# State-space powers stored sixteen times over, reloaded as a plain transfer of 128 rows

## The diff under test

`coef` loses its axis h, which held every value twice. The scratch gets 16 copies where it had 2 (and grows from 256 KB to 2 MB); each of eight stores, one per t and g, reads 32 partitions and writes each row of 512 bytes 16 times. The reload was 16 rows of 16 KB, each read 8 times over; it is now 128 different rows of 16 KB. Its destination and its size are the same.

```diff
-        coef = part(rest, 27136, 512).rearrange("p (g h r s) -> p g h r s", g=2, h=2, r=2)
+        coef = part(rest, 27136, 256).rearrange("p (g r s) -> p g r s", g=2, r=2)
...
             act.wait_ge(S["coef_ready"], 1)
             for t in range(CH):
-                act.dma_start(a["coef_rows"][t].rearrange("g h k n -> k (g h) n"),
-                              coef[32 * t:32 * t + 32].rearrange("p g h r s -> p (g h) (r s)")).then_inc(S["coef_stored"], 16)
+                for g in range(2):
+                    act.dma_start(a["coef_rows"][t, g].rearrange("c k n -> k c n"),
+                                  coef[32 * t:32 * t + 32, g].rearrange("k r s -> k (r s)").unsqueeze(1).to_broadcast([NDK, 16, P])
+                                  ).then_inc(S["coef_stored"], 16)
             for i in range(2):
                 act.wait_ge(S["uT_done"], i + 1)
                 copy(uT[:, 2 * i:2 * i + 2, :], banks[4 + i][:, :].rearrange("p (m t) -> p m t", m=2)).then_inc(S["uT_copy"], 1)
                 if i == 0:
-                    act.wait_ge(S["coef_stored"], 16 * CH)
-                    back = a["coef_rows"].rearrange("t g h k n -> (t g h) (k n)").unsqueeze(1).to_broadcast([4 * CH, 8, 4096])
-                    act.dma_start(XW_flat, back).then_inc(S["coef_back"], 16)
+                    act.wait_ge(S["coef_stored"], 16 * 2 * CH)
+                    act.dma_start(XW_flat, a["coef_rows"].rearrange("t g c k n -> (t g c) (k n)")).then_inc(S["coef_back"], 16)
...
-            halves = lambda r: r.rearrange("p (g s) -> p g s", g=2).unsqueeze(2).to_broadcast([P, 2, 2, HD])
-            V.tensor_tensor(coef[:, :, :, 0, :], halves(c1), halves(c2), ALU.subtract)
-            link(V.tensor_tensor(coef[:, :, :, 1, :], halves(c3), halves(c4), ALU.add))
+            halves = lambda r: r.rearrange("p (g s) -> p g s", g=2)
+            V.tensor_tensor(coef[:, :, 0, :], halves(c1), halves(c2), ALU.subtract)
+            link(V.tensor_tensor(coef[:, :, 1, :], halves(c3), halves(c4), ALU.add))
...
-    aps["coef_rows"] = nc.dram_tensor("coef_rows", [CH, 2, 2, NDK, P], F32, kind="Internal").ap()
+    aps["coef_rows"] = nc.dram_tensor("coef_rows", [CH, 2, 16, NDK, P], F32, kind="Internal").ap()
```

## The program it belongs to

```
for direction in range(2):
    dt = exp(log_dt);  mag = exp(lr * dt)
    ab_re, ab_im = mag * cos(li * dt), mag * sin(li * dt)
    f = ((ab - 1) / lambda)                      # complex
    bu = einsum('bsgc,gpc->bsgp', u, b)          # complex, 16 channels per group
    x = f * bu
    s = associative_scan(s * ab + x)             # over the sequence
    y += einsum('bsgp,gcp->bsgc', s, c)          # real part
```

## Where the time went without the edit

| What | Value |
|---|---|
| median of 3 runs | 1225.62 us |
| the profiled execution: its own time, its span | 1228.32 us, 1226.4 us |
| PE, DVE, ACT busy over the span | 94%, 35%, 17% |
| coef store, 4 transfers of 64 KB, issued from 20.6 to 22.0 us | last one landed at 30.06 us |
| reload of 2048 KB, issue to landing | 17.9 us |
| DVE at L790, idle until the reload landed | 2.9 us |
| two operations that write coef (L760, L761), 128x256 each | 0.42 us each |
| one over 128x128 just before them (L758) | 0.28 us |
| mean DMA rate from 35 to 45 us | 222 and 205 GB/s (5 us stretches) |
| DMA rate in the expert stage | 428 GB/s |
| TensorE's granted clock, 30 to 35 us, 50 to 60 us | 0.76, 0.82 |

### Profiler output for the unedited kernel

One profiled execution on the slowest core, in us unless ns is written; L12 is line 12 of the kernel. 1 busy time (PEld: TensorE's weight loads), 2 busy tenths in 40 slices (PEclk: granted clock), 3 DMA queues, 4 the chain that ended last, 5 costly groups with the idle time before them and its releaser, 6 DMA issues.

```text
span 1226.4 us, 14781 instructions
## 1 busy us (share of the span) xinstructions
PE 1151.3 (94%) x5808; PEld 538.9 (44%) x5808; DVE 427.4 (35%) x826; ACT 213.7 (17%) x393; POOL 54.7 (4%) x70
## 2 busy tenths in 40 slices
PE   5899998998999999998989999989898999999896
PEld 5456887844434434333334333434333333333332
DVE  7869864444222222223222222222222222222222
ACT  3413444302111111111111111111110111111111
POOL 3830000001000000000000000000000000000000
PEclk9899999999999999999999999999999999999999
DMA  9833132667999999999999999999999999999993
GB/s 349 260 101 140 70 137 95 246 265 284 428 427 428 429 428 430 428 428 428 428 429 429 428 428 429 428 428 429 429 429 429 428 430 429 428 428 428 429 428 131
DMA packets 48148, 444.52 MB, mean 362 GB/s; under 512 B 7792, under 2 KB 9968, under 8 KB 23184
## 3 DMA queue, kind: packets, MB, share of 16 engines
q1 hardware_dynamic: 47392, 441.65, 86.5%
q10 hardware_dynamic: 720, 2.36, 0.8%
HBM read 442.68 MB, written 1.31 MB: 362 GB/s over the span
## 4 chain that ended last, share of the span: by engine, by line
PE 57%; DMA 37%; DVE 3%; ACT 1%; issue 0%; SPq 0%; ACTq 0%; DVEq 0%
DMA ring<-w_gate_up 23%; PE bank L1412 23%; DMA rest<-w_gate_up 12%; PE bank L1428 9%; PE bank L1262 5%; PE bank L1231 3%; PE bank L1378 3%; PE bank L1385 3%; PE bank L1311 2%; PE bank L1419 2%; DMA ring<-coef_rows 1%; PE bank L1305 1%; PE bank L1218 1%; PE bank L1252 1%; PE bank L1187 1%; PE bank L1282 1%
## 5 line engine op out<-in xcount | busy, mean ns | idle before, releaser
L1412 PE MATMUL bank<-ring,rest 128*64 128x512 f32 x1536 | 354.4, 601 | 18.1 <-DMA ring<-w_gate_up 17.8
L1412 PEld LDWEIGHTS bank<-ring,rest 128*64 128x64 f32 x1536 | 109.3, 138 | 238.6 <-issue 194.0
L500 ACT ACTIVATE rest<-bank 128x256 f32<-128x256 f32 (+2 forms) x198 | 94.2, 492 | 535.4 <-PE bank L1419 331.0
L1428 PE MATMUL bank<-ring,rest 128*64 128x512 f32 x768 | 175.4, 598 | 0.0
L1412 PE MATMUL bank<-rest 128*64 128x512 f32 x512 | 125.7, 601 | 19.6 <-DMA rest<-w_gate_up 19.6
L1055 DVE COPY rest<-bank 64x512 f32<-64x512 f32 x32 | 21.9, 683 | 318.3 <-PE bank L1428 318.3
L1030 DVE TENSOR_SCALAR rest<-bank 64x512 f32<-64x512 f32 x64 | 43.7, 683 | 179.2 <-PE bank L1412 179.2
L659 ACT ACTIVATE rest<-rest 64x512 f32<-64x512 f32 x64 | 40.0, 625 | 364.8 <-DVE rest L1030 364.8
L1378 PE MATMUL bank<-rest 128*128 128x128 f32 x544 | 94.2, 303 | 1.3 <-DVE rest L1020 1.3
L1378 PEld LDWEIGHTS bank<-rest 128*128 128x128 f32 x544 | 72.6, 195 | 44.8 <-issue 40.5
L1428 PEld LDWEIGHTS bank<-ring,rest 128*64 128x64 f32 x768 | 50.8, 136 | 88.8 <-issue 85.0
(11 more groups left out here) (252 smaller groups left out, 787.5 us busy)
## 6 DMA issues: line engine op xcount, KB each, us to landing
ring<-w_gate_up SPq DMA_DIRECT2D x96, 2048.0 KB, 25.5
ring<-w_down SPq DMA_DIRECT2D x48, 2048.0 KB, 28.7
rest<-w_gate_up SPq DMA_DIRECT2D x32, 2048.0 KB, 25.5
rest<-w_down SPq DMA_DIRECT2D x16, 2048.0 KB, 28.7
ring<-w_in SPq DMA_DIRECT2D x19, 1024.0 KB, 7.8
ring<-w_out SPq DMA_DIRECT2D x4, 1024.0 KB, 5.9
rest<-b_tr SPq DMA_DIRECT2D x1, 2048.0 KB, 16.9
ring<-coef_rows ACTq DMA_DIRECT2D x1, 2048.0 KB, 17.9
```

What stands on the lines that cost most here:

```text
L500: copy = lambda o, i, **k: nc.scalar.activation(o, i, ACT.Copy, **k)
L1412: ins = mm(banks[4 + ch][CAP * half:CAP * half + CAP, :], here[:, kt, CAP * b:CAP * b + CAP], slot(q, kt)[:, D * half + 512 * ch:D * half ...
L1428: ins = mm(banks[7][CAP * half:CAP * half + CAP, :], acT[:, kt, :], w[:, 512 * half:512 * half + 512], start=kt == 0, stop=kt == KT - 1)
```

## Timing with the edit

Run time went up by 0.91%.

The changed kernel takes 1240.23 us, the median of seven runs (1234.74 to 1243.38). The kernel before, run again beside it, has a median of 1229.11 us over seven runs (1225.0 to 1232.03), more than the 1225.62 us of its first three. The ratio is 1.0091, with a 95% interval of 1.007 to 1.0112: the change costs 11.1 us. The code after the stores has moved down by one line, so L1187 and L1231 of before are L1188 and L1232 here, and L790 is L791.

What follows compares the result with a forecast made beforehand. Coef's store and reload, then VectorE and TensorE's state-space jobs, were taken to set the end. Store 8 us, minus 4.5 idle and 0.3 VectorE, plus about 1.5 clock: 5 us later, 1231 us, range 1225 to 1240.

Steps and rivals of the forecast that it cites:

- delay of the store: Coef store, 4096 packets of 512 bytes beside SyncE's queue: lands 8 us later, between 5 and 13.
- the clock term: TensorE matmuls run at a lower clock after the longer idle time: about 1.5 us added.
- its other terms: Beside store and clock: at most 4.5 us back from TensorE's idle, 0.3 us from VectorE's two shorter operations.
- Cost of a packet: Coef store on ACT's queue: about 25 ns per 512-byte packet, so 4096 take 102 engine-us, 6.4 us on all 16.
- strongest way to a slower kernel: Store packets cost twice 25 ns, or reload stays slow from contention; full store shift counts, 1238 us; slower given 0.42.
- Issues: Coef store on ACT's queue: eight issues take some 1.8 us more than four.
- TensorE moves with the store: ScalarE's second uT copy waits for the store, TensorE's q, k, v jobs for that copy: the same 8 us later.
- Faster reload: Coef reload: 5 to 8 us off 17.87 us, of which at most 4.5 come back through TensorE's idle.
- The two shorter operations: VectorE's two shorter operations in the changed kernel give 0.3 us.
- The rest of the kernel passed this on: After the state-space jobs at 58.46 us, TensorE frees weight-load slots, so a shift reaches the end nearly whole.
- Bound of a gain: Before the reload landed VectorE idled only 2.9 us, bounding any gain even with a free store; faster given 0.03.

## Review

### Why the prediction was wrong

The prediction was 1231 us, 5.4 above the time it started from, with at most 1240; measured were 1240.23, and 11.1 us over the kernel before. The kernel before, at 1229.11 us over seven runs, accounts for 3.5 of the 9.2 us between forecast and measurement. The direction was right. The delay of the store was put too small by half, and the clock term had the wrong sign, which hid a part of that: with the measured delay and its other terms as they were, the sum would have come to some 14 us.

**Main cause.** The sixteen-fold store of 4096 packets of 512 bytes shares the DMA engines with SyncE's loads, which got about as many packets through as it did while both had work, and ScalarE, which waits for the store, holds up TensorE. The store landed at 47.45 us instead of 30.06, and TensorE's q, k, v jobs started at 48.52 instead of 31.38. With SyncE's later loads held until the store had landed, it landed at 37.85 us and the kernel took 1230.98 us, a ratio of 1.0006 to the kernel before. With the store changed alone the kernel took 1240.5 us; with the reload alone, 1229.28 against 1229.24.

| Kernel | Store landed | q, k, v jobs | State-space jobs | Left at some 234 us | Time, ratio |
|---|---|---|---|---|---|
| before | 30.06 | 31.38 | 58.46 | 0 | 1229.11, 1 |
| changed | 47.45 | 48.52 | 70.98 | 10.1 | 1240.23, 1.0091 |
| later loads held | 37.85 | 38.94 | 62.38 | 1.7 | 1230.98, 1.0006 |
| b_tr and all later loads held | 32.47 | 33.53 | 61.88 | 1.0 | 1232.4, 1.0018 |
| wait and reload on SyncE's queue | 47.1 | 35.74 | 61.93 | 2.8 | 1233.99, 1.0029 |

The fifth column is how much later than before the same group of matmuls (L1305 of the kernel before, at 233.89 us) starts. Each ratio is to the kernel before as it ran beside it. With the later loads held the store was 7.8 us late, about what the prediction had said, and only 1.7 us were left: TensorE's idle time ahead of the state-space jobs and a stretch at a lower clock behind it, both below, took up the rest.

**Cost of a packet: near enough.** The prediction read 25 ns for one of 512 bytes; they took 26.6 ns in the changed kernel, and 34.6 ns with little beside them. Its strongest way to a slower kernel, 1238 us, had packets at twice the cost or a reload that stays slow; the kernel became slower than that with neither.

**Delay of the store: the step that failed.** It was put at 8 us, between 5 and 13, and was 17.4. The estimate was the packets' own engine time, 5.6 us more than before, and 1.8 us more for issuing; it named SyncE's traffic and put hardly anything on it. It left out what SyncE issues while the store is still going: two units of w_in, the masks and the gains, 1024, 1024, 768, 384 and 384 KB. While both queues had work, about one packet of SyncE's went through for each of the store's: from 36 to 44 us they were 1115 and 1137 packets, at 95 and 26.6 ns. The store moved 142 packets per us there, a third of the 444 per us (1777 from 24 to 28 us) that it moved with b_tr and all later loads held. Of the 17.4 us, 2.4 remained when b_tr and all that follows it were held, 5.4 more came with b_tr, the fifth w_in unit and c_tr, and 9.6 with the later loads. The Trainium skill, "DMA: Bandwidth & Descriptors", section "Queues, rings and completion order", says that an engine goes round its queues and changes over at packet boundaries; equal turns agree with the counts in the trace, 1137 against 1115 packets, though the counts do not show how many of the profile's packets make one turn. What follows here: the queue with the smaller packets got the smaller share of bytes, 0.57 MB against 2.60.

**Issues: missed in part.** Eight were to take 1.8 us more than four. They took 13.5 us where four had taken 1.8, because the later ones took 1.0 to 5.4 us each. That kept ScalarE from its first uT copy until 34.05 us. It would matter only where ScalarE no longer waits for the store itself.

**TensorE moves with the store: right.** 17.1 us for 17.4. Putting the second uT copy ahead of the wait brought nothing (1239.7 us), as the copies that empty TensorE's banks stood behind the same wait and behind 12.9 us of ScalarE's other operations. With the wait and the reload on SyncE's queue, which was idle then, TensorE ran on and the kernel took 1233.99 us: some 7.6 of the 11.1 us were this hold.

**Faster reload: right in kind, larger than said, and it bought nothing.** It was put at 5 to 8 us off 17.87 and was 9.1 off: 8.8 us instead of 17.9. The cause that the prediction named, the repeated reads, is shown: with rows read eight times over and no SyncE traffic a packet of 16 KB still took 1.19 us, with 128 different rows 0.74 us, and 0.61 us when different rows were read from b_tr. TensorE had 4.52 us of idle in front of its state-space jobs, and those came back, as predicted: 17.1 became 12.5 us at 70.98. The plain reload was not needed for that: with the store changed alone the reload took 12.9 us, and the state-space jobs started at 70.68 us all the same. The two shorter operations that write coef gave the 0.3 us that was said (0.42 us each became 0.29 and 0.28).

**Lower clock: wrong sign.** 1.5 us were added for it. TensorE idled for 17.8 us, its granted clock fell to 0.50 of full speed (1.2 GHz), and yet its 48 matmuls took 22.53 us where they had taken 22.56 behind an idle time of 1.87 us. In both kernels 3.4 us of them ran at 0.50, from 48.5 to 51.9 us here and from 32.6 to 36.0 before. On the other hand the idle time of 4.52 us in front of the state-space jobs was gone, and with it a stretch at 0.50 from 58.46 to 63.1 us. The chain of waits of the kernel before had there

```profile
58.46 3.68 PE bank L1187 x64
62.15 7.66 PE bank L1231 x16
```

and the changed kernel has 2.02 and 7.06 us for the same work, 2.3 us less. So 12.5 us became 10.3 by the matmuls at 100.31 us (89.98 before) and 10.1 at 243.96 (233.89 before). The rest of the kernel passed this on, as predicted, and 11.1 us were measured; the 1.0 us between is within what the runs scatter. The two profiled executions differ by more at their ends, 13.0 us of span: 32 matmuls of 128x128 at 297.39 us took 5.53 us with the granted clock at 0.50 for a part of them, where they had taken 4.01 at full speed. The same matmuls took 5.54 us in the kernel with the reload changed alone, which was no slower than before (1229.28 us), so this is not put down to the change; nor is the rest of the difference, which no run here explains.

**Bound of a gain: right, by another way.** It was put at 2.9 us, VectorE's idle time. With the small store of before and a plain reload of 11.5 us, VectorE started 2.9 us earlier and the first state-space jobs 4.9 us earlier, but 0.9 us were left 50 us on, and the ratio was 1.0001 (0.9986 to 1.0016).

### What to carry to other kernels

Before a transfer is cut into more and smaller packets, price it beside everything that the other queues issue until it would land, up to one packet of theirs for each of its own, and not by its own engine time. If many small packets must go, hold the loads that nobody needs yet: that gave back some 9 of 11 us here, while holding all loads from b_tr on was no better (1232.4 us). And where an engine's queue waits for a transfer, look at all that stands behind the wait in its order, the emptying of banks too; the wait is best put on a queue that is idle then.

### What the runs showed of the hardware

- Reading 16 rows of 16 KB eight times each from HBM took 1.15 to 1.19 us per packet of 16 KB, reading 128 different rows 0.61 to 0.79.
- An issue of 512 packets is not free on the engine that makes it: in the changed kernel the first three took 0.35 to 0.5 us each, later ones 1.0 to 5.4. This held ScalarE for 13.5 us in the changed kernel and for 8.5 us when little else ran.
- VectorE's product over 128x2048 took 2.29 us when GpSimd was idle or done, and up to 3.33 beside GpSimd's tensor-tensor operations; one of those over 128x496 (L375) took 1.04 us when VectorE was idle and 2.97 beside it. Not every product paid: with the reload changed alone one took 2.33 us at 45.04, and it was GpSimd's operation over 128x16 (L368) beside it that took 2.26 us where it took 0.22 before. So a VectorE chain of 10.4 us (47.95 to 58.4) became one of 6.9 (56.31 to 63.2) by starting later. The Trainium skill, "SBUF — State Buffer", section "SBUF: two separate sides", says that VectorE and GpSimd share a pair of ports under an exclusive lock, and that a VectorE operation with two inputs in SBUF contends for it; the trace agrees in that the two engines hold each other up, now one and now the other, as the products of 2.33 and 3.33 us show.
